# Where moving tiles begin in memory, relative to the weights, in a two-layer encoder kernel

## The chip, the cores and the metric

The kernel runs on one core of a Trainium2 chip. The metric is the device time of one execution in microseconds (us). Each number of "times" below is the median of several executions.

## The reference

The reference is a two-layer encoder over 512 tokens of width 1024. Each layer has a gated feed-forward block (2816 hidden channels), a mixer and a second feed-forward block. The even layer's mixer is differential attention beside neighbourhood attention. The odd layer's mixer is a linear recurrence beside latent attention. Cut to what the change touches:

```python
def swiglu(x, wg, wu, wd):
    return (jax.nn.silu(x @ wg) * (x @ wu)) @ wd

for l in range(DEPTH):                     # DEPTH = 2
    x = x + 0.5 * swiglu(rmsnorm(x, ffn1_norm[l]), ffn1_wg[l], ffn1_wu[l], ffn1_wd[l])
    h = rmsnorm(x, mix_norm[l])
    ...                                    # x = x + even_mixer(h, ...) or odd_mixer(h, ...)
    x = x + 0.5 * swiglu(rmsnorm(x, ffn2_norm[l]), ffn2_wg[l], ffn2_wu[l], ffn2_wd[l])
return rmsnorm(x, final_norm)
```

## The kernel before

Channels lie on the 128 partitions and tokens along the free dimension. Every float32 operand of a large matmul is kept as a high part and a low part of type float32r (`wh`/`wl` for weights, `xgh`/`xgl`, `tmh`/`tml`, `ash`/`asl` and so on for activations), and `three` (L357 to L361) issues three matmuls for each product: high by high (L359), high weights by low activations (L360), low weights by high activations (L361). Each one loads 128 columns of weights (512 bytes per partition) and then streams a moving tile of 256 or 512 columns. The profile names them `ps<-moving,weights`.

Weights arrive as 161 units of 128x2048 (1 MB) in order. SP's queue loads them into two buffers `raw`; ScalarE rounds them to `wh` (`split_hi`, `left_hi`), VectorE subtracts to get `wl` (`split_lo`, `left_lo`).

There are four feed-forward blocks. Each has three parts in order:

- The first three pairs of weight units are projected up plainly (`ffn_up_pe`): moving tiles of 512 columns, the rows of `xgh` and `xgl`.
- The other eight pairs (RP = 8) go through a Strassen-Winograd scheme: `prods_pe` runs one round for each pair, with 14 products (`STEPS`, 7 for the gate and 7 for the up weights). A product is four k-steps of `three`, so 12 matmuls with moving tiles of 256 columns. Eight products of a round stream sums of activation quadrants from `tmh`/`tml`; six stream the quadrants B11, B21 and B22 themselves, which lie in `xgh`/`xgl`, where `right` (L503) finds them: rows 2048 bytes apart, half a row each. VectorE forms weight sums (`left_sum`) and low parts five products ahead, ScalarE the high parts six ahead; `copy_act` and `comb_dve` take the products out of PSUM. The quadrants are written by `right_hi` and `right_lo` before the first round.
- The way down (`down_pe`, `down_last_pe`): 11 units of 48 matmuls, moving tiles of 512 columns, from `ash`/`asl` for even units and from the first part of `tmh`/`tml` for odd ones (`a_part`). The last unit of the last block (`final_pe`) streams halves of 256 columns.

The mixers use the same helper with tiles of their own. Of these the text below names `mxh`/`mxl`, `knh`/`knl` (attention outputs and keys), `cqh`/`cql` (latent queries), `uh`/`ul` (recurrence input), `dTh`/`dTl` and `bTh`/`bTl` (turned probabilities).

Where a tensor lies follows from the order of the `sb(...)` calls: the allocator lays one behind the other, each rounded up to 32 bytes, and an `ExitStack` that is closed gives its place back. `x`, `xgh`, `xgl`, `raw`, `wh` and `wl` have sizes that are multiples of 16384 bytes per partition, and `rB`, `sqt`, `acc`, `ones` and `ident` are multiples of 512. Then come `gain` (224 bytes), `cvec` (192) and `small` (544), together 960 bytes, that is 64 short of a multiple of 256. So `xgh`, `xgl`, `wh` and `wl` all begin at the same place modulo 256 bytes (and modulo 512), and each tensor from `a32` on (`tmh`, `tml`, `ash`, `asl`, `mxh`, `mxl`, `knh`, `knl`, `uh`, `ul`, `bTh`, `vbh`, ...) begins 64 bytes before such a place. The 48 bytes of `xcp_end` and its rounding bring `qrh`, `krh`, `cqh`, `cql`, `dTh` and `dTl` back to the weights' place. "Phase" below is the start of a tile less the start of the weights, modulo 256 bytes unless it says 512.

Of the kernel before, what the change touches and what calls it, by code (L numbers as in the profile page):

```python
# [24 lines left out]
F32 = mybir.dt.float32  # L25
F32R = mybir.dt.float32r

P = 128
SEQ, D, FF = 512, 1024, 2816
# [23 lines left out]
HALF = SEQ // 2  # L53
# [4 lines left out]
B11, B21, B22 = range(4, 7)  # L58
# [6 lines left out]
def build_trunk(nc, xT, units, gains, consts, colvec, lamvec, rpb, ident_d, perm_d, rope_a, rope_d, masks_d, last_gain, out):  # L65
    ctx = ExitStack()
    with ctx:
# [3 lines left out]
        def sb(name, shape, dt=F32, stack=ctx):  # L71
            return stack.enter_context(nc.sbuf_tensor(name, shape, dt))
# [4 lines left out]
        xgh = sb("xgh", [P, KD, SEQ], F32R, xg_mem)  # L77
        xgl = sb("xgl", [P, KD, SEQ], F32R, xg_mem)
# [11 lines left out]
        gain = sb("gain", [P, 7 * KD])  # L90
        cvec = sb("cvec", [P, 48])
        small = sb("small", [P, 136])


        ffn_mem = ExitStack()
        a32 = sb("a32", [P, NF, SEQ], F32, ffn_mem)
        tmh = sb("tmh", [P, 4, 4, HALF], F32R, ffn_mem)
        tml = sb("tml", [P, 4, 4, HALF], F32R, ffn_mem)
        tg = sb("tg", [P, 2, SEQ], F32, ffn_mem)
        sg = sb("sg", [P, 2, SEQ], F32, ffn_mem)  # L100
        mc = sb("mc", [P, 2, 3, HALF], F32, ffn_mem)
        sum_mem = ExitStack()
        ws = sb("ws", [P, 4, SEQ], F32, sum_mem)
        sum_mem.close()
        ash = sb("ash", [P, 2, SEQ], F32R, ffn_mem)
        asl = sb("asl", [P, 2, SEQ], F32R, ffn_mem)
        xn = a32[:, 14:22, :]
# [3 lines left out]
        even_mem = ExitStack()  # L111
# [32 lines left out]


        pN = sb("pN", [P, 2, 5 * P], F32, even_mem)
        bTh = sb("bTh", [P, 2, 3, 2 * P], F32R, even_mem)
        bTl = sb("bTl", [P, 2, 3, 2 * P], F32R, even_mem)

        bm = sb("bm", [P, 2, 8, 8, WIN], F32, even_mem)  # L150
        qb32 = sb("qb32", [P, 2, SEQ], F32, even_mem)
        mxl = sb("mxl", [P, 4, SEQ], F32R, even_mem)

        sB = sqt[:, :, :].rearrange("p s (h k) -> p s h k", h=2)
# [2 lines left out]
        odd_mem = ExitStack()  # L157
# [11 lines left out]
        rg_mem.close()  # L169
        knh = sb("knh", [P, 4, SEQ], F32R, odd_mem)  # L170
        knl = sb("knl", [P, 4, SEQ], F32R, odd_mem)
        sb("xcp_end", [P, 12], F32, odd_mem)
        qrh = sb("qrh", [P, 2, SEQ], F32R, odd_mem)
        qrl = sb("qrl", [P, 2, SEQ], F32R, odd_mem)
        krh = sb("krh", [P, 2, SEQ], F32R, odd_mem)
# [327 lines left out]
        def right(b, k):  # L503

            if b < B11:
                return tmh[:, b, k, :], tml[:, b, k, :]
            rows, cols = {B11: (k, slice(0, HALF)), B21: (4 + k, slice(0, HALF)), B22: (4 + k, slice(HALF, SEQ))}[b]
            return xgh[:, rows, cols], xgl[:, rows, cols]

        def left_count(f, r, j):  # L510

# [172 lines left out]
        def right_part(i):  # L684

            rows, cols = ((slice(0, 4), slice(0, HALF)), (slice(4, 8), slice(0, HALF)), (slice(4, 8), slice(HALF, SEQ)))[i]
            return xgh[:, rows, cols], xgl[:, rows, cols], xn[:, rows, cols]

        def sums_hi(act, f, t):
            act.wait_ge(s_sum, (4 + 8 * RP) * f + (1, 3, 3, 4)[t])  # L690
# [6 lines left out]
        def right_hi(act, f, B, i):  # L697
            if i == 0:
                act.wait_ge(xg_free, f + 1)
            else:  # L700
                act.wait_ge(w_half, 2 * (B + 2 * NS))
            h, _, x32 = right_part(i)
            nc.scalar.activation(h, x32, ACT.Copy).then_inc(s_hi, 1)

        def right_lo(dve, f, i):
            dve.wait_ge(s_hi, (7 + 12 * RP) * f + 9 + i)
            h, l, x32 = right_part(i)
            nc.vector.tensor_tensor(l, x32, h.bitcast(F32), ALU.subtract).then_inc(s_lo, 1)  # L708
# [2 lines left out]

        def a_part(i, k2):

            return (ash[:, k2, :], asl[:, k2, :]) if i % 2 == 0 else (tmh[:, 0, 2 * k2:2 * k2 + 2, :], tml[:, 0, 2 * k2:2 * k2 + 2, :])

        def a_tile(i, k2, j=0):
            a = a32[:, bass.ds(2 * i + 4 * j + k2, 1), :]
            return a if i % 2 == 0 else a.rearrange("p o (a b) -> p (o a) b", a=2)

        def a_hi_act(act, f, i, j=0):  # L720

            for k2 in range(2):
                act.wait_ge(a32_done, 22 * f + 2 * i + 4 * j + k2 + 1)
                if i == 0 and k2 == 0 and isinstance(j, int):
                    act.wait_ge(s_lo, left_count(f, RP - 1, 12))
                nc.scalar.activation(a_part(i, k2)[0], a_tile(i, k2, j), ACT.Copy).then_inc(a_hi, 1)

        def a_lo_dve(dve, f, i, j=0):
            for k2 in range(2):
                dve.wait_ge(a_hi, 22 * f + 2 * i + 4 * j + k2 + 1)  # L730
                h, l = a_part(i, k2)
                nc.vector.tensor_tensor(l, a_tile(i, k2, j), h.bitcast(F32), ALU.subtract).then_inc(a_lo, 1)
# [2014 lines left out]
```

## Time and profile before

| | us |
|---|---|
| median of 3 runs | 1916.97 |
| lowest and highest of them | 1916.32, 1918.15 |
| span of the profiled execution, first to last instruction | 1912.0 |
| TensorE (PE) matmul busy | 1878.0 |
| VectorE (DVE) busy | 1305.9 |
| ScalarE (ACT) busy | 920.3 |
| GpSimd (POOL) busy | 222.7 |

The profile is of one execution. The time of a run is some 5 us more than the span of the profiled execution, for what lies outside the first and last instruction. In its rows L12 is line 12 of the kernel; PE is TensorE's matmul and PEld its weight load. Matmuls are pipelined: a matmul's own duration overlaps those of its neighbours, so what a stream of them costs is the distance from one start to the next, and that is read from the timeline, by the first and the last start and the number between.

### The profile page before, as it was taken

How to read it: one execution, taken by the hardware profiler on the slowest of the kernel's cores; microseconds unless marked ns; L12 is line 12 of the kernel's file. 1: busy time of each engine (PE TensorE's matmuls, PEld its weight loads, DVE VectorE, ACT ScalarE, POOL GpSimd, SP SyncE). 2: the span in 40 equal slices, each digit the busy share in tenths (PEclk: the TensorE clock that was granted, in tenths of full speed). 3: DMA queues.
4: the chain of work that ended last, by engine and by line, in shares of the span. 5: the costliest groups of instructions: out<-in, count | busy, mean ns of one | idle time of the engine just before them, and what ended most of it. 6: DMA issues, size and time to landing. Idle time of an engine off the chain costs nothing.

```text
span 1912.0 us, 31629 instructions
## 1 busy us (share of the span) xinstructions
PE 1878.0 (98%) x11410; PEld 1640.7 (86%) x11410; DVE 1305.9 (68%) x1921; ACT 920.3 (48%) x1589; POOL 222.7 (12%) x205
## 2 busy tenths in 40 slices
PE   8999999999999999999999999999999999999998
PEld 6899988778888889997888999888776788999887
DVE  7899843567656679983357989435796677999434
ACT  5455532427556445552243555333487543555323
POOL 0100000210233210000021000001146221000001
PEclk9999999999999999999999999999999999999999
DMA  5233332222211323333222232322321022333331
GB/s 179 69 109 110 112 107 99 92 89 55 91 45 47 104 71 111 102 117 111 88 88 89 89 121 98 132 88 88 103 86 45 23 69 86 111 110 108 112 105 60
DMA packets 36718, 177.72 MB, mean 93 GB/s; under 512 B 12560, under 2 KB 14096, under 8 KB 16160
## 3 DMA queue, kind: packets, MB, share of 16 engines
q1 hardware_dynamic: 34496, 173.24, 26.8%
q10 hardware_dynamic: 1952, 2.85, 0.5%
q8 instruction: 50, 0.82, 0.2%
q0 software_dynamic: 192, 0.59, 0.1%
q14 instruction: 28, 0.23, 0.0%
HBM read 174.56 MB, written 2.10 MB: 92 GB/s over the span
## 4 chain that ended last, share of the span: by engine, by line
PE 90%; DVE 4%; ACT 3%; issue 1%; DMA 1%; POOL 0%; ACTq 0%; POOLq 0%; DVEq 0%
PE ps L359 29%; PE ps L361 28%; PE ps L360 28%; PE ps L1690 1%; DVE wl L287 1%; ACT wh L283 1%; PE ps L1713 1%; PE ps L1222 1%; PE ps L1294 1%; DMA raw<-in_units 1%; DVE u L2503 0%; PE ps L1421 0%; PE ps L1284 0%; PE ps L1204 0%; DVE xgl L412 0%
## 5 line engine op out<-in xcount | busy, mean ns | idle before, releaser
L359 PE MATMUL ps<-xgh,wh 128*128 128x256 f32 (+1 forms) x1472 | 495.7, 337 | 9.7 <-DVE xgl L708 3.9
L361 PE MATMUL ps<-xgh,wl 128*128 128x256 f32 (+1 forms) x1472 | 490.9, 334 | 0.0
L360 PE MATMUL ps<-xgl,wh 128*128 128x256 f32 (+1 forms) x1472 | 489.9, 333 | 0.0
L287 DVE TENSOR_TENSOR wl<-raw,wh 128x2048 fp32r<-128x2048 f32 (+1 forms) x92 | 212.7, 2312 | 351.6 <-ACT wh L283 351.4
L359 PE MATMUL ps<-tmh,wh 128*128 128x256 f32 (+1 forms) x1344 | 411.0, 306 | 0.0
L360 PE MATMUL ps<-tml,wh 128*128 128x256 f32 (+1 forms) x1344 | 410.1, 305 | 0.0
L361 PE MATMUL ps<-tmh,wl 128*128 128x256 f32 (+1 forms) x1344 | 409.6, 305 | 0.0
L283 ACT ACTIVATE wh<-raw 128x2048 fp32r<-128x2048 f32 (+1 forms) x92 | 174.6, 1898 | 358.1 <-PE ps L361 356.9
L359 PEld LDWEIGHTS ps<-xgh,wh 128*128 128x128 f32 x1472 | 278.0, 189 | 42.6 <-issue 5.3
L360 PEld LDWEIGHTS ps<-xgl,wh 128*128 128x128 f32 x1472 | 278.1, 189 | 29.5 <-issue 2.2
L361 PEld LDWEIGHTS ps<-xgh,wl 128*128 128x128 f32 x1472 | 278.1, 189 | 27.8
L359 PEld LDWEIGHTS ps<-tmh,wh 128*128 128x128 f32 x1344 | 252.9, 188 | 14.6
L360 PEld LDWEIGHTS ps<-tml,wh 128*128 128x128 f32 x1344 | 252.9, 188 | 14.5
L361 PEld LDWEIGHTS ps<-tmh,wl 128*128 128x128 f32 x1344 | 252.6, 188 | 14.5
L581 DVE TENSOR_TENSOR wl<-ws,wh 128x512 fp32r<-128x512 f32 x256 | 175.1, 685 | 22.5 <-ACT wh L570 22.5
L570 ACT ACTIVATE wh<-ws 128x512 fp32r<-128x512 f32 x256 | 156.8, 624 | 33.6 <-PE ps L361 17.3
L605 ACT ACTIVATE mc<-ps 128x256 f32<-128x256 f32 x192 | 73.2, 381 | 189.5 <-PE ps L361 189.5
L446 POOL TENSOR_TENSOR acc<-acc,sqt 128x512 f32<-128x512 f32 x35 | 52.4, 1497 | 929.4 <-ACT sqt L435 925.5
L359 PE MATMUL ps<-ash,wh 128*128 128x512 f32 (+1 forms) x400 | 155.5, 389 | 1.8 <-DVE wl L287 1.8
L361 PE MATMUL ps<-ash,wl 128*128 128x512 f32 (+1 forms) x400 | 154.5, 386 | 0.0
L360 PE MATMUL ps<-asl,wh 128*128 128x512 f32 (+1 forms) x400 | 154.5, 386 | 0.0
L581 DVE TENSOR_TENSOR wl<-raw,wh 128x512 fp32r<-128x512 f32 x192 | 131.2, 685 | 0.0
(318 smaller groups left out, 2654.1 us busy)
## 6 DMA issues: line engine op xcount, KB each, us to landing
raw<-in_units SPq DMA_DIRECT2D x160, 1024.0 KB, 5.0
out<-xg SPq DMA_DIRECT2D x4, 512.0 KB, 2.6
relb<-in_rpb SPq DMA_DIRECT2D x64, 24.0 KB, 2.2
x<-in_xT ACTq DMA_DIRECT2D x2, 512.0 KB, 6.9
x<-in_xT SPq DMA_DIRECT2D x2, 512.0 KB, 7.6
raw<-in_units SPq DMA_DIRECT2D x2, 256.0 KB, 5.6
raw<-in_units ACTq DMA_DIRECT2D x2, 256.0 KB, 9.5
xg<-in_last_gain ACTq DMA_DIRECT2D x1, 512.0 KB, 3.7
```

The costliest lines, as they stand in the source:

```text
L283: nc.scalar.activation(wh[:, c % 2, 0:n], raw[:, c % 2, 0:n], ACT.Copy).then_inc(w_hi, 1)
L287: nc.vector.tensor_tensor(wl[:, c % 2, 0:n], raw[:, c % 2, 0:n], wh[:, c % 2, 0:n].bitcast(F32), ALU.subtract).then_inc(w_lo, 1)
L359: nc.tensor.matmul(dst, lh, rh, start=first, stop=False, skip_group_check=onto)
L360: nc.tensor.matmul(dst, lh, rl, start=False, stop=False, skip_group_check=onto)
L361: return nc.tensor.matmul(dst, ll, rh, start=False, stop=last, skip_group_check=onto)
L446: nc.gpsimd.tensor_tensor(acc[:, :], acc[:, :], sqt[:, b % 2, :], ALU.add).then_inc(sq_sum, 1)
L570: ins = nc.scalar.activation(slot(wh, B, j), operand(B, j), ACT.Copy)
L581: ins = nc.vector.tensor_tensor(slot(wl, B, j), operand(B, j), slot(wh, B, j).bitcast(F32), ALU.subtract)
L605: nc.scalar.activation(mc[:, x_, (A11, S2, S1).index(a), :], ps[:, 4 * x_, 0:HALF], ACT.Copy).then_inc(s_copy, 1)
L1222: mm = nc.tensor.matmul(ps[:, b + m, :], qb[r, a, t * P:(t + 1) * P], kb[r, a, :], start=s == 0, stop=s == 2)
L1294: mm = nc.tensor.matmul(ps[:, 6 + u % 2, 0:P], aT_of(aT, u)[:, k, :], va[:, k, a * P:(a + 1) * P], start=k == 0, stop=k == TT - 1)
L1690: mm = nc.tensor.matmul(ps[:, mla_bank(i) + t, :], q[:, t * P:(t + 1) * P], k, start=half == 0 and s == 0, stop=half == 1 and s == 2)
```

## The change

Filler tensors that nothing reads or writes shift what is allocated behind them, and two sets of operand tiles are placed differently:

- `phase` (64 bytes) before `a32`: everything from `a32` on moves 64 bytes up, to phase 0.
- `tm_phase` (192 bytes) keeps `tmh` and `tml` at phase -64. Both get 256 bytes more, so that `tmh` is at +192 and `tml` at -64 modulo 512. The two-row pieces that the odd units of the way down stream are now `tah` and `tal`, 64 bytes into `tmh` and `tml`, at phase 0.
- `ash_phase` (64 bytes) brings `ash` and `asl` to phase 0 (256 bytes off modulo 512).
- `bT_phase` (192 bytes) keeps `bTh`/`bTl` at phase -64; `mxl_phase` (64 bytes) brings `mxl` to 0; `xcp_end` grows by 192 bytes so that what follows keeps phase 0.
- `right_tiles`: the quadrants B11, B22 and B21 lie packed one behind the other in `xgh` and `xgl` from 64 bytes on, each k-step 1024 bytes after the one before (so at phase +64), instead of in half rows 2048 bytes apart at phase 0. `right`, `right_part`, `right_hi` and `right_lo` go by it.

```diff
         small = sb("small", [P, 136])
+        sb("phase", [P, 16])
         ffn_mem = ExitStack()
         a32 = sb("a32", [P, NF, SEQ], F32, ffn_mem)
-        tmh = sb("tmh", [P, 4, 4, HALF], F32R, ffn_mem)
-        tml = sb("tml", [P, 4, 4, HALF], F32R, ffn_mem)
+        sb("tm_phase", [P, 48], F32, ffn_mem)
+        tmh_mem = sb("tmh", [P, 4 * 4 * HALF + 64], F32R, ffn_mem)
+        tml_mem = sb("tml", [P, 4 * 4 * HALF + 64], F32R, ffn_mem)
+        tmh, tml = (m[:, 0:16 * HALF].rearrange("p (t k n) -> p t k n", t=4, k=4) for m in (tmh_mem, tml_mem))
+
+        tah, tal = (m[:, 16:16 + 2 * SEQ].rearrange("p (k n) -> p k n", k=2) for m in (tmh_mem, tml_mem))
         tg = sb("tg", [P, 2, SEQ], F32, ffn_mem)
         sg = sb("sg", [P, 2, SEQ], F32, ffn_mem)
         mc = sb("mc", [P, 2, 3, HALF], F32, ffn_mem)
+        sb("ash_phase", [P, 16], F32, ffn_mem)
...
         pN = sb("pN", [P, 2, 5 * P], F32, even_mem)
+        sb("bT_phase", [P, 48], F32, even_mem)
         bTh = sb("bTh", [P, 2, 3, 2 * P], F32R, even_mem)
...
         qb32 = sb("qb32", [P, 2, SEQ], F32, even_mem)
+        sb("mxl_phase", [P, 16], F32, even_mem)
         mxl = sb("mxl", [P, 4, SEQ], F32R, even_mem)
...
-        sb("xcp_end", [P, 12], F32, odd_mem)
+        sb("xcp_end", [P, 60], F32, odd_mem)
...
             if b < B11:
                 return tmh[:, b, k, :], tml[:, b, k, :]
-            rows, cols = {B11: (k, slice(0, HALF)), B21: (4 + k, slice(0, HALF)), B22: (4 + k, slice(HALF, SEQ))}[b]
-            return xgh[:, rows, cols], xgl[:, rows, cols]
+            i = (B11, B21, B22).index(b)
+            return right_tiles(xgh, i)[:, k, :], right_tiles(xgl, i)[:, k, :]
+
+        def right_tiles(buf, i):
+
+            o = 16 + (0, 8, 4)[i] * HALF
+            return buf[:, :, :].rearrange("p k s -> p (k s)")[:, o:o + 4 * HALF].rearrange("p (k n) -> p k n", k=4)
...
-            return xgh[:, rows, cols], xgl[:, rows, cols], xn[:, rows, cols]
+            return right_tiles(xgh, i), right_tiles(xgl, i), xn[:, rows, cols]
...
-            return (ash[:, k2, :], asl[:, k2, :]) if i % 2 == 0 else (tmh[:, 0, 2 * k2:2 * k2 + 2, :], tml[:, 0, 2 * k2:2 * k2 + 2, :])
+            return (ash[:, k2, :], asl[:, k2, :]) if i % 2 == 0 else (tah[:, k2, :], tal[:, k2, :])
...
-            a = a32[:, bass.ds(2 * i + 4 * j + k2, 1), :]
-            return a if i % 2 == 0 else a.rearrange("p o (a b) -> p (o a) b", a=2)
+            return a32[:, bass.ds(2 * i + 4 * j + k2, 1), :]
```

## Rows read from the trace of the kernel before

**Rows 1.** The page: busy time of each engine, and the chain that ended last, by engine.
```profile
PE 1878.0 (98%) x11410; PEld 1640.7 (86%) x11410; DVE 1305.9 (68%) x1921; ACT 920.3 (48%) x1589; POOL 222.7 (12%) x205
PE 90%; DVE 4%; ACT 3%; issue 1%; DMA 1%; POOL 0%; ACTq 0%; POOLq 0%; DVEq 0%
```

**Rows 2.** Groups by line and shape, PE: xcount | busy us, mean ns | idle before.
```profile
L360 PE MATMUL ps<-tml,wh 128*128 128x256 f32 x1024 | 283.5, 277 | 0.0
...
L360 PE MATMUL ps<-xgl,wh 128*128 128x512 f32 x704 | 274.0, 389 | 0.0
...
L360 PE MATMUL ps<-xgl,wh 128*128 128x256 f32 x768 | 215.9, 281 | 0.0
...
L360 PE MATMUL ps<-asl,wh 128*128 128x512 f32 x368 | 145.5, 395 | 0.0
```

**Rows 3.** Timeline of PE over one round: start us, duration us; products' first matmuls.
```profile
158.68 0.28 PE L359 MATMUL ps<-xgh,wh 128*128 128x256 f32 x1
...
160.10 0.28 PE L359 MATMUL ps<-xgh,wh 128*128 128x256 f32 x1
...
161.54 0.29 PE L359 MATMUL ps<-tmh,wh 128*128 128x256 f32 x1
...
162.91 0.28 PE L359 MATMUL ps<-tmh,wh 128*128 128x256 f32 x1
...
165.63 0.28 PE L359 MATMUL ps<-xgh,wh 128*128 128x256 f32 x1
...
178.19 0.28 PE L359 MATMUL ps<-xgh,wh 128*128 128x256 f32 x1
```

**Rows 4.** Timeline of PE, projection up, first block (108 matmuls from start to start).
```profile
49.94 0.39 PE L359 MATMUL ps<-xgh,wh 128*128 128x512 f32 x1
...
74.42 0.39 PE L359 MATMUL ps<-xgh,wh 128*128 128x512 f32 x1
```

**Rows 5.** Timeline of PE, one unit of the way down (48 matmuls).
```profile
338.27 0.39 PE L359 MATMUL ps<-tmh,wh 128*128 128x512 f32 x1
...
349.47 0.39 PE L359 MATMUL ps<-ash,wh 128*128 128x512 f32 x1
```

**Rows 6.** Timeline of PE, odd mixer: turned probabilities (8 matmuls), output projection (9).
```profile
1447.38 0.28 PE L359 MATMUL ps<-dTh,xgh 128*128 128x256 f32 x1
...
1448.34 0.28 PE L361 MATMUL ps<-dTh,xgl 128*128 128x256 f32 x1
...
1508.23 0.39 PE L361 MATMUL ps<-knh,wl 128*128 128x512 f32 x1
...
1510.33 0.39 PE L361 MATMUL ps<-knh,wl 128*128 128x512 f32 x1
```

**Rows 7.** Timeline of PE, the last unit's first halves (48 matmuls from start to start).
```profile
1889.78 0.28 PE L359 MATMUL ps<-ash,wh 128*128 128x256 f32 x1
...
1895.43 0.28 PE L359 MATMUL ps<-ash,wh 128*128 128x256 f32 x1
```

**Rows 8.** Busy us by engine, two stretches: rounds, and the way down.
```profile
core 0: us, PE busy (x) PEld busy (x) DVE busy (x) ACT busy (x) POOL busy (x), PEclk, DMA share, GB/s
120.00:140.00 20.00, 20.00 (x175) 20.00 (x174) 18.14 (x34) 10.96 (x22) 0.00 (x0) 1.00 0.31 105
...
280.00:300.00 20.00, 20.00 (x87) 16.11 (x86) 6.99 (x6) 5.91 (x6) 0.00 (x0) 1.00 0.18 60
```

**Rows 9.** Waits from 119.64 to 236 us (six rounds): us in total, times, longest.
```profile
DVE a L626 <- PE ps L361: 6.1, 7, 1.2
DVE wl L581 <- ACT wh L570: 4.1, 6, 0.7
...
DVE tg L626 <- PE ps L361: 1.8, 6, 0.3
```

**Rows 10.** Timeline of PE where the rounds end and the way down begins.
```profile
236.64 0.28 PE L361 MATMUL ps<-tmh,wl 128*128 128x256 f32 x1
237.36 0.50 PE L359 MATMUL ps<-ash,wh 128*128 128x512 f32 x1 [0.44 <-DVE wl L287]
```

**Rows 11.** The page's costliest group: what ended PE's idle time before it.
```profile
L359 PE MATMUL ps<-xgh,wh 128*128 128x256 f32 (+1 forms) x1472 | 495.7, 337 | 9.7 <-DVE xgl L708 3.9
```

## The prediction

> **What bounds the kernel now.** I read the page first. PE is busy for 1878.0 of 1912.0 us and holds 90% of the chain that ended last [rows 1], so the end is set by how fast PE gets through its 11410 matmuls, and every nanosecond between two starts counts. Then I read what a matmul costs by shape. Its own duration is no price, because matmuls overlap, but it gives a first sign: tiles of one and the same shape differ by buffer. 256 columns take 277 ns from `tml` and 281 from `xgl`; 512 columns take 389 from `xgl` and 395 from `asl` [rows 2]. The order is reversed between the shapes, so it is no property of a buffer alone.
>
> The timeline gives the prices. In the projection up (512 columns, phase 0) 108 matmuls take 74.42 - 49.94 = 24.48 us, 226.7 ns each [rows 4]. On the way down (512 columns, phase -64) 48 take 349.47 - 338.27 = 11.20 us, 233.3 ns each [rows 5]. In a round (256 columns) the product at phase 0 that follows another such takes 161.54 - 160.10 = 1.44 us for 12, 120 ns each, and two products in a row at phase -64 take 165.63 - 162.91 = 2.72 us for 24, 113.3 ns each [rows 3]. All these streams run without idle time, at a granted clock of 1.00, the 2.4 GHz level [rows 8]. Further tiles confirm the two classes: `dTh` (256 columns, phase 0) takes 0.96 us for 8, 120 ns, and `knh` (512 columns, phase -64) 2.10 us for 9, 233.3 ns [rows 6]. `dTh` has k-steps of 1024 bytes, as `tmh` has, and is still slow: it is the phase that the two classes share, not the distance of the rows. One row doesn't fit: the last unit's halves (256 columns of `ash`, phase -64) take 5.65 us for 48, 117.7 ns [rows 7]. I keep it as a bound.
>
> So with the weights, a 512-column tile wants phase 0 and a 256-column one phase -64, and 6.7 ns is the difference both ways. Before the change, two large sets are each on the wrong side: the way down, and the six products of a round that stream B11, B21 and B22.
>
> **The way down.** Units with 512-column tiles: 11 in each of three blocks and 10 in the last, 43. At the projection's price a unit takes 48 x 226.7 = 10.88 us instead of 11.20, so 0.32 less; 43 x 0.32 = 13.8 us. Nothing else bounds this stretch: DVE is busy 6.99 and ACT 5.91 of 20 us, and the DMA share is 0.18 there against 0.31 in the rounds [rows 8]. The unit of 1 MB every 10.9 us is slower than the rounds' one each 9.8 us (two in a round of 19.51 us) [rows 3], so the loads keep up. Bounds for the part: nothing (the tiles stay at 233.3) and 13.8. I take 13.8, since shape, weights and order of the projection's matmuls are the same and only the place differs.
>
> **The rounds.** A round takes 178.19 - 158.68 = 19.51 us for 14 products [rows 3]. If all 14 ran as the two measured ones at phase -64, 1.36 us each, it would take 19.04: 0.47 less. That includes the price of changing over between the classes (the first product after two slow ones takes 1.37 [rows 3]). For 32 rounds this is 15.0 us. From it go: in the first round of each block PE stands before the second product until the low part of B21 is ready (`xgl` L708, 3.9 us in all four blocks [rows 11]), so what the first product gains, 0.06 to 0.08, is lost, 0.3 in all; and at the end of the last round PE waits for the way down's first `wl`, 237.36 - 236.64 = 0.72 us from start to start [rows 10]. That chain (ACT then DVE, whole unit) starts when PE leaves the weights of the 11th product, so the three products behind it gain nothing, about 0.1 a block, 0.4 in all. That leaves 14.3 us.
>
> What is not shown anywhere is a tile at phase +64, where the change puts the quadrants. The nearest rows on one side are phase -64, equally far from the weights' place (113.3), on the other phase 0 (120). I take 113.3, because a shift of one 64-byte step is what both have in common and because the k-steps become 1024 bytes as in `tmh`; the bounds are 14.3 us and nothing. With the 117.7 of the halves [rows 7] it would be 2304 x 2.3 = 5.3 us. Below nothing I allow one further step of 6.7 ns, 2304 x 6.7 = 15.4 us lost, since the classes seen are one such step apart.
>
> Is there a second bound behind PE in a round? DVE is busy 18.14 of 20 us [rows 8], so 17.7 of a round's 19.51, against 19.04 wanted. It also stands 6.1 + 1.8 us behind PE and 4.1 behind ACT in six rounds [rows 9], 2.0 a round, of which the 1.3 behind PE give way when PE gets faster. 19.51 - 1.3 = 18.2 is under 19.04. DVE fits, with 0.8 to spare, and PE waits for no left operand now.
>
> `right_hi` and `right_lo` write as many elements as before into packed tiles; I cost that at nothing, and if it were one instruction slower PE's wait of about 1 us a block would show it at once [rows 11].
>
> **The mixers.** `mxh`/`mxl` and `knh`/`knl` (96 matmuls each in the output projections) and `uh`/`ul` (48) go from phase -64 to 0: 240 x 6.6 = 1.6 us if PE is the bound there. Some of them fill gaps between attention steps, so I take 0.8 and bounds of 0 and 1.6. `bTh`/`bTl` stay where they are and their weights move, so 96 matmuls of 256 columns go from phase 0 to -64: at most 0.6. The last unit's 96 halves go to phase 0, 117.7 to 120: 0.2 lost. Together 0.8.
>
> **The sum.** 13.8 + 14.3 + 0.8 = 28.9 us. Against the profiled execution: 1912.0 - 28.9 = 1883.1. The median of the runs is 5 us over that span, so 1916.97 - 28.9 = 1888.1 us, ratio 0.985.
>
> **A rule that speaks against it.** The rows say that the same matmul with the same kind of weights costs 226.7 or 233.3 ns by where its moving tile lies [rows 4, 5]. The Trainium skill, "TensorE: Matmul & The Clock Gate", section "Step-by-step: what each phase is for", says that the moving operand and the weight load have independent read ports, so that loading the next weights doesn't slow the running matmul; by that the place couldn't matter and the time would stay at 1917. It is the fourth rival below. This trace disagrees as far as it can: two sizes, reversed in sign, each in several buffers.
>
> **Rivals.**
> 1. The quadrants gain nothing at +64: the two sides of the weights' place are not alike. Then only 13.8 + 0.8 remain: 1902.4 us. For it: no row is at +64. Against it: nothing but symmetry.
> 2. The way down doesn't gain, since modulo 512 bytes `ash`, `asl` and `tah` are 256 off the weights and not at 0 as `xgh` is, and a weight tile is 512 bytes long. Only 14.3 + 0.8: 1901.9 us.
> 3. Slower: the period is 512 bytes, and `tmh` moves from -64 to +192 within it. `tmh` is the moving tile in two of three matmuls of eight products, 32 x 8 x 8 = 2048 matmuls. If each goes from 113.3 to 120, 13.7 us are lost; with the way down unchanged for rival 2's reason and the quadrants unchanged too, 1917.0 + 13.7 = 1930.7 us. It decides as soon as a product from `tmh` takes over 1.42 us. For it: every tile measured keeps the same phase modulo 512 as modulo 256, so the trace can't tell the two. Against it: nothing seen.
> 4. Nothing happens, 1916 to 1918 us: what differs between the stretches is the work beside PE (DVE 18.14 against 6.99 us of 20 [rows 8]) and not the place. Against it: `knh`, in the midst of attention, costs what the way down costs, and within a round the price changes with the tile at once [rows 3, 6].
> 5. DVE becomes the bound in a round after all, and half of the rounds' gain is lost: 1895.3 us.
>
> **How the numbers follow.** Forecast 0.60, rival 1 0.13, rival 2 0.08, rival 3 0.06, rival 4 0.07, rival 5 0.06. The predicted time is the forecast's, 1888. Its own range is 1884 to 1892 (mixers at either bound, a few tenths in each stage). The range 1882 to 1904 takes in rivals 1, 2 and 5, 0.87 in all, less some for errors of size. The low end allows +64 to be better than -64 by 2.6 ns a matmul. Faster by over 0.2% (3.8 us, about what a measurement of this kernel can tell from none): 0.60 + 0.13 + 0.08 + 0.06 = 0.87. Same 0.07, slower 0.06.
>
> **What would show it.** On the timeline after: a unit of the way down takes 10.88 us; a product from `xgh` takes 1.36 and a round 19.04; a product from `tmh` stays at 1.36; the projection up stays at 226.7 ns. Products from `xgh` at 1.44 mean rival 1, a unit at 11.20 rival 2, products from `tmh` above 1.36 rival 3, PE waiting for `wl` L581 within a round rival 5. The prediction is wrong if the place acts with a longer period than 256 bytes, or if +64 and -64 differ.

## The result, and the profile after

| | before | after |
|---|---|---|
| median, us (4 runs each, side by side) | 1917.56 | 1906.07 |
| lowest to highest | 1916.32 to 1918.47 | 1901.87 to 1907.75 |
| span of the profiled execution | 1912.0 | 1904.0 |

The ratio is 0.9939, with a 95% interval of 0.9927 to 0.9951. The kernel got faster by 11.5 us, and the forecast was 28.9. The time lies 2 us above the upper end of the range. The runs of the changed kernel are also further apart (5.9 us) than those of before (2.2 us). A run's time is 1.8 us over its own span (1905.84 and 1904.0), not some 5 as said ahead of the prediction: the rest of those 5 is that the profiled execution of the kernel before was itself some 3 us shorter than its timed runs.

PE is still what sets the end. These are the page's line of PE and its line of the chain, which answer to [rows 1]:

```profile
PE 1870.8 (98%) x11410; PEld 1647.6 (87%) x11410; DVE 1308.3 (69%) x1921; ACT 920.9 (48%) x1589; POOL 222.8 (12%) x205
...
PE 91%; DVE 4%; ACT 2%; issue 1%; DMA 1%; POOL 0%; ACTq 0%; POOLq 0%; DVEq 0%
```

The groups by shape (count | busy us, mean ns of one | idle before) answer to [rows 2]:

```profile
L368 PE MATMUL ps<-tml,wh 128*128 128x256 f32 x1024 | 286.6, 280 | 0.0
...
L368 PE MATMUL ps<-xgl,wh 128*128 128x256 f32 x768 | 214.6, 279 | 0.0
...
L369 PE MATMUL ps<-ash,wl 128*128 128x512 f32 x368 | 143.2, 389 | 0.0
```

The way down went where it should, from 395 to 389 ns. The quadrants from `xgl` went only from 281 to 279. And `tml`, which was not to change, rose from 277 to 280. So this view already says that the missing gain sits in the rounds: one kind of tile gained too little there, and the other lost.

The timeline gives the prices (start us, duration us; the first matmuls of products, 12 matmuls apart unless said). A round of the second block, answering to [rows 3]:

```profile
742.37 0.28 PE L367 MATMUL ps<-xgh,wh 128*128 128x256 f32 x1
...
743.79 0.28 PE L367 MATMUL ps<-xgh,wh 128*128 128x256 f32 x1
...
745.20 0.28 PE L367 MATMUL ps<-tmh,wh 128*128 128x256 f32 x1
...
748.03 0.28 PE L367 MATMUL ps<-tmh,wh 128*128 128x256 f32 x1
...
762.16 0.28 PE L367 MATMUL ps<-xgh,wh 128*128 128x256 f32 x1
```

The second `xgh` product takes 745.20 - 743.79 = 1.41 us, and two `tmh` products 748.03 - 745.20 = 2.83. That is 117.8 ns a matmul for both. The round takes 762.16 - 742.37 = 19.79 us, where [rows 3] had 19.51. The same stretch in the third block:

```profile
1087.84 0.28 PE L367 MATMUL ps<-xgh,wh 128*128 128x256 f32 x1
...
1089.25 0.28 PE L367 MATMUL ps<-xgh,wh 128*128 128x256 f32 x1
...
1090.66 0.28 PE L367 MATMUL ps<-tmh,wh 128*128 128x256 f32 x1
...
1093.39 0.28 PE L367 MATMUL ps<-tmh,wh 128*128 128x256 f32 x1
...
1107.22 0.28 PE L367 MATMUL ps<-xgh,wh 128*128 128x256 f32 x1
```

Here `xgh` costs 1.41 again, but two `tmh` products take 2.73 us, 113.8 ns a matmul, and the round 19.38. Every address is the same as in the second block. So the place of a tile can't be all that sets its price: **`tmh` at -64 has two prices, 113.3 and 117.8 ns, and something else chooses**. Blocks 1, 2 and 4 are of the slow kind and block 3 of the other.

The quadrants at +64 have a second price too, though it shows only briefly. In the first round of blocks 1 and 3 PE stops for 1 us before the second product (B21), and behind the stop that product runs at 113.6 ns (here 11 matmuls in 1.25 us, block 3); in blocks 2 and 4 it runs at 117.8.

```profile
1050.41 0.28 PE L368 MATMUL ps<-xgl,wh 128*128 128x256 f32 x1
...
1051.66 0.28 PE L367 MATMUL ps<-tmh,wh 128*128 128x256 f32 x1
```

A unit of the way down (48 matmuls), answering to [rows 5]:

```profile
337.30 0.39 PE L367 MATMUL ps<-tmh,wh 128*128 128x512 f32 x1
...
348.18 0.39 PE L367 MATMUL ps<-ash,wh 128*128 128x512 f32 x1
```

A unit takes 10.88 us, 226.7 ns a matmul, where it took 233.3. In the odd mixer's output projection, which answers to [rows 6], 9 matmuls from `knh` take 2.05 us (1501.89 to 1503.94), 227.8 ns each. The projection up starts its 108 matmuls at 49.94 and ends them at 74.42, as in [rows 4].

**Where the span's 8.0 us come from.** The way down of a block went from 123.07 to 119.59 us in three blocks and from 111.87 to 108.71 in the last: 13.6 saved. The eight rounds of a block went from 158.1 or 158.2 us to 160.06, 160.09, 157.25 and 160.09: 4.8 lost. The mixers and the rest lost 0.8 between them. -13.6 + 4.8 + 0.8 = -8.0.

What the mixers lost is the granted clock. In the odd mixer of the changed kernel it fell to 0.50, the 1.2 GHz level, for 3.4 us (the columns are those of [rows 8]):

```profile
1370.00:1378.70 8.70, 5.05 (x21) 3.54 (x20) 8.60 (x9) 7.32 (x10) 2.86 (x3) 1.00 0.10 19
1378.70:1382.10 3.40, 3.40 (x10) 2.66 (x9) 3.40 (x2) 2.06 (x4) 2.48 (x2) 0.50 0.64 267
```

Before it fell PE was busy for 5.05 of 8.70 us. The kernel before has the same work there, PE busy for 5.09 of 8.70 us, and kept 1.00. The kernels run for this study let one read what such a fall costs. The stretch of the odd mixer, from the last matmul of the way down to the next block's first round, takes 286.5 us at 1.00 throughout (the way down alone, below), 288.1 or 288.2 with one fall of 3.4 us, and 289.0 with one of 6.8 us. That of the even mixer takes 342.7 to 342.8 at 1.00, 344.4 with 3.4 us at 0.50, 345.8 to 346.3 with 6.8 us, and 347.7 with 10.2 us. So a fall of 3.4 us costs about 1.6 us, as much as some of the differences looked for here. Below, the rounds and the way down are therefore compared by themselves: in them the clock stood at 1.00 in every profiled execution.

The same falls probably make up most of the 3.5 us by which the medians moved more than the spans: the profiled execution of the kernel before had none (mean clock 0.999), and its later timed runs have 0.995 to 0.997. They are not all of the spread of the changed kernel's runs, since 1901.87 and 1906.29 us both have 0.997. A block that changes from the slow to the fast kind is worth 2.8 us (160.09 - 157.25), and how many of the four do so in an execution would account for the rest; only the profiled execution shows which did.

### The profile page after: what moved, and what is told of

Same layout as the page of the kernel before. It is cut to its first block, busy times and chain, and to the rows that moved or that the text cites. A ratio compares the mean times of both kernels' runs of the same rounds, so it can differ in the third digit from the quotient of the medians.

```text
span 1904.0 us, 31629 instructions
## 1 busy us (share of the span) xinstructions
PE 1870.8 (98%) x11410; PEld 1647.6 (87%) x11410; DVE 1308.3 (69%) x1921; ACT 920.9 (48%) x1589; POOL 222.8 (12%) x205
## 4 chain that ended last, share of the span: by engine, by line
PE 91%; DVE 4%; ACT 2%; issue 1%; DMA 1%; POOL 0%; ACTq 0%; POOLq 0%; DVEq 0%
PE ps L367 29%; PE ps L369 28%; PE ps L368 28%; PE ps L1702 1%; DVE wl L295 1%; ACT wh L291 1%; PE ps L1725 1%; PE ps L1234 1%; PE ps L1306 1%; DMA raw<-in_units 1%; DVE u L2515 0%; PE ps L1433 0%; PE ps L1296 0%; PE ps L1216 0%; DVE xgl L420 0%
## 5 line engine op out<-in xcount | busy, mean ns | idle before, releaser
L367 PE MATMUL ps<-xgh,wh 128*128 128x256 f32 (+1 forms) x1472 | 494.1, 336 | 8.9 <-DVE xgl L721 4.0
L367 PE MATMUL ps<-tmh,wh 128*128 128x256 f32 (+1 forms) x1344 | 410.8, 306 | 0.0
L367 PEld LDWEIGHTS ps<-xgh,wh 128*128 128x128 f32 x1472 | 276.4, 188 | 41.9 <-issue 5.5
L367 PEld LDWEIGHTS ps<-tmh,wh 128*128 128x128 f32 x1344 | 252.4, 188 | 12.4
L618 ACT ACTIVATE mc<-ps 128x256 f32<-128x256 f32 x192 | 73.4, 382 | 195.6 <-PE ps L369 195.6
L367 PE MATMUL ps<-ash,wh 128*128 128x512 f32 (+1 forms) x400 | 153.2, 383 | 1.6 <-DVE wl L295 1.6
```

Of the source, the lines that this page charges most:

```text
L367: nc.tensor.matmul(dst, lh, rh, start=first, stop=False, skip_group_check=onto)
L618: nc.scalar.activation(mc[:, x_, (A11, S2, S1).index(a), :], ps[:, 4 * x_, 0:HALF], ACT.Copy).then_inc(s_copy, 1)
```

## The experiments

First I asked which part of the change costs, then what chooses between the two prices, and last whether the gain can be had. "Start to start" is meant throughout. Each experiment is an edit of the changed kernel, except for two kernels of nothing but matmuls. The comparison is always with the kernel before on the same chip.

### The way down alone

```diff
-            i = (B11, B21, B22).index(b)
-            return right_tiles(xgh, i)[:, k, :], right_tiles(xgl, i)[:, k, :]
+            rows, cols = {B11: (k, slice(0, HALF)), B21: (4 + k, slice(0, HALF)), B22: (4 + k, slice(HALF, SEQ))}[b]
+            return xgh[:, rows, cols], xgl[:, rows, cols]
```

The quadrants go back to half rows at phase 0, in `right` and in `right_part`; all else stays as changed.

> The change without its quadrant part: B11, B21 and B22 stay in half rows 2048 bytes apart at phase 0; the rest as changed (ash, tah, mxl and so on at 0, tmh at +192 modulo 512). Theory A (the rounds of the changed kernel are slow because the quadrants at +64 run at 117.8 ns and the tmh products behind them stay at that rate): tmh products back at 1.36 us, a round at 19.5, a unit down at 10.88, total about 1903. Theory B (tmh products are slow because tmh moved to +192 modulo 512): tmh products stay near 1.41 us, a round goes to about 19.9, total about 1915.

Measured: 1903.91 us (1902.50 to 1904.18), ratio 0.9927 (0.9910 to 0.9944), span 1900.7. A round takes 19.52 us in all four blocks. The timeline of one:

```profile
746.10 0.29 PE L367 MATMUL ps<-tmh,wh 128*128 128x256 f32 x1
...
748.83 0.28 PE L367 MATMUL ps<-tmh,wh 128*128 128x256 f32 x1
```

The second `xgh` product is back at 1.45 us (744.65 to 746.10) and `tmh` at 2.73 for two, 113.8 ns, though `tmh` lies where the change put it. So the loss of the rounds comes with the quadrants at +64. The other half of the change, alone, is at least as fast as the whole (1903.9 against 1906.1): its rounds take 4.9 us less in all, and its odd mixer, at a clock of 1.00, 0.8 less than before, while the even mixer had a fall of 6.8 us.

### tmh back at -64 modulo 512

```diff
-        sb("tm_phase", [P, 48], F32, ffn_mem)
-        tmh_mem = sb("tmh", [P, 4 * 4 * HALF + 64], F32R, ffn_mem)
-        tml_mem = sb("tml", [P, 4 * 4 * HALF + 64], F32R, ffn_mem)
+        sb("tm_phase", [P, 112], F32, ffn_mem)
+        tmh_mem = sb("tmh", [P, 4 * 4 * HALF], F32R, ffn_mem)
+        tml_mem = sb("tml", [P, 4 * 4 * HALF], F32R, ffn_mem)
```

> The changed kernel with tmh and tml both at -64 modulo 512 as before the change (filler of 448 bytes, no extra 256 bytes); quadrants still packed at +64. Theory A: rounds stay at 19.8 us, or flip to 19.4 in single blocks. Theory B: tmh products return to 1.36 us in every block and a round is 19.4 us or less, total about 1900.

Measured: 1909.35 us (one run), span 1907.6, a round 19.79 us in all four blocks. On the timeline one `tmh` product:

```profile
746.49 0.28 PE L367 MATMUL ps<-tmh,wh 128*128 128x256 f32 x1
...
747.91 0.28 PE L367 MATMUL ps<-tmh,wh 128*128 128x256 f32 x1
```

1.42 us, with `tmh` where it was before modulo 512. The period of 512 bytes, rival 3's cause, is not what slowed it. The round shown is one of the steady ones. In the first round of blocks 1 to 3 the `tmh` products run at 113.3 up to the eighth product; then PE starts the ninth one late, 205 ns behind the matmul ahead of it instead of 113, and from there on all run at 117.8.

### The quadrants at -64

```diff
-            o = 16 + (0, 8, 4)[i] * HALF
+            o = 48 + (0, 8, 4)[i] * HALF
```

> The changed kernel with the quadrants packed from 192 bytes on, so at phase -64 (+192 modulo 512) instead of +64. Theory A: all 14 products at 1.36 us, a round 19.04, total 1906 less 32 x 0.75 = 24 us less, about 1884. Theory B: with both sets at +192 modulo 512 nothing gets better, a round stays at 19.8 us, total 1906.

Measured: 1911.78 us (1909.83 to 1912.00), ratio 0.9963 (0.9949 to 0.9977), span 1910.0. This was the largest miss of the study: all 14 products now lie where [rows 3] has 113.3 ns, and from the second round on all run at 117.8. One round of the second block:

```profile
745.61 0.28 PE L367 MATMUL ps<-xgh,wh 128*128 128x256 f32 x1
...
765.39 0.28 PE L367 MATMUL ps<-xgh,wh 128*128 128x256 f32 x1
```

The rows are one round, 168 matmuls, apart: 19.78 us, 117.7 ns each. So +64 is not needed for the slow price. But the stream isn't slow from its start. The first round of the third block, from the third product to the ninth:

```profile
1054.91 0.28 PE L367 MATMUL ps<-tmh,wh 128*128 128x256 f32 x1
...
1061.71 0.28 PE L367 MATMUL ps<-tmh,wh 128*128 128x256 f32 x1
...
1062.96 0.28 PE L369 MATMUL ps<-tmh,wl 128*128 128x256 f32 x1
1063.32 0.36 PE L367 MATMUL ps<-tmh,wh 128*128 128x256 f32 x1
```

The five products of the first two rows take 6.80 us for 60 matmuls, 113.3 ns each, what was expected of all. Then PE starts the ninth product 0.36 us behind the matmul ahead of it, and from there on the block runs at 117.8. Blocks 1 and 4 do the same; block 2 is slow already behind the stop before its second product. So a stream keeps the price that it has, a stop of PE can change it, and without a product at phase 0 nothing brought it back. A product at 0 costs 120 itself, but the products behind it run at 113.3. I had read a cost of place where the chip shows a state that a stream keeps.

The kernel before shows the same change and its repair. In the first round of its blocks 1 to 3 the ninth product, at -64 and started late, runs at 117.3 ns (11 matmuls in 1.29 us), and behind the next product, B21 at phase 0, the stream is back at 113.3:

```profile
91.85 0.28 PE L360 MATMUL ps<-tml,wh 128*128 128x256 f32 x1
...
93.14 0.28 PE L359 MATMUL ps<-xgh,wh 128*128 128x256 f32 x1
```

### Matmuls alone: the map of places

Only matmuls of one kind after another, no other engine at work beside them; the outputs are not the reference's. The inner loops:

```python
for before in (0, 64, 448):
    for p in PHASES:                 # 0, 32, ... 480
        product(before, 256, 2)      # 24 matmuls at one phase
        product(p, 256, 4)           # 48 at the next
```

and the same with 512 columns, behind 0 and 64.

> A kernel of matmuls alone, the reference's work left out: two buffers of weights, and 16 moving buffers that begin 0, 32, 64 ... 480 bytes after the weights' place modulo 512. Streams of 48 matmuls of 256 columns at each phase behind 24 at phase 0, then behind 24 at +64, then behind 24 at +448 (-64), and streams of 512 columns (36) behind 24 at phase 0 and at +64. Theory A: 256 columns cost 120 ns at 0, 117.8 at +64, 113.3 at -64 behind phase 0, but 117.8 at -64 behind +64; 512 columns 226.7 at 0 and 233.3 at -64. Theory B: 113.3 at 448 but 117.8 at 192, whatever goes before.

Measured in one execution, ns per matmul over the second half of each stream:

| phase, bytes | 256 columns, behind 0 | behind +64 | behind -64 | 512 columns, behind 0 | behind +64 |
|---|---|---|---|---|---|
| 0 | 120.0 | 120.0 | 120.0 | 226.7 | 226.7 |
| 32 | 117.8 | 116.7 | 116.7 | 233.4 | 233.2 |
| 64 | 117.8 | 117.8 | 117.8 | 228.9 | 228.7 |
| 96 | 120.0 | 120.0 | 120.0 | 233.2 | 233.5 |
| 128 | 118.6 | 118.6 | 118.8 | 233.6 | 232.0 |
| 160 | 117.3 | 117.2 | 117.4 | 234.5 | 234.1 |
| 192 (-64) | **113.3** | **117.8** | **113.3** | 233.3 | 233.5 |
| 224 | 118.3 | 118.3 | 118.3 | 233.3 | 233.3 |

The phases from 256 to 480 give the same again. Rows of the timeline: 24 matmuls at 192 behind +64, and 15 at 448 behind a stream at 480.

```profile
257.55 0.28 PE L72 MATMUL ps<-m,wh 128*128 128x256 f32 x1
...
260.37 0.28 PE L72 MATMUL ps<-m,wh 128*128 128x256 f32 x1
...
337.97 0.28 PE L72 MATMUL ps<-m,wh 128*128 128x256 f32 x1
...
339.67 0.28 PE L72 MATMUL ps<-m,wh 128*128 128x256 f32 x1
```

They read 117.5 and 113.3 ns. Four things follow. The period is 256 bytes. The steady price at +64 is 117.8 and not 113.3, in a stream with no neighbours of another kind. Of eight places one, -64, has two prices far apart at 256 columns: 113.3 behind 0 or -64, 117.8 behind +64 (at 32 the prices are 117.8 and 116.7). And a matmul at phase 0 is not the only thing that leads to 113.3. Before the stream of the last two rows, one at -64 ran at 117.8, one of 24 at +64 and one of 48 at 480 followed, and behind these it runs at 113.3 with no stop and nothing at phase 0 between. Since nothing ran beside PE, rival 4 falls too.

In the map the weights never move, so it can't tell the place itself from the place less that of the weights. One tile of the whole kernel can: `bTh` and `bTl` lie at the same place modulo 256 bytes before and after, and only their weights `vbh`/`vbl` move, from the same place to 64 bytes above it. Three matmuls at the end of a stream of six, before (L359) and after (L367), then the next one's start:

```profile
563.47 0.28 PE L359 MATMUL ps<-bTh,vbh 128*128 128x256 f32 x1
...
563.83 0.22 PE L359 MATMUL ps<-bTh,vbh 128*128 128x128 f32 x1
...
561.89 0.28 PE L367 MATMUL ps<-bTh,vbh 128*128 128x256 f32 x1
...
562.23 0.22 PE L367 MATMUL ps<-bTh,vbh 128*128 128x128 f32 x1
```

That is 120 ns before and 113.3 after; over all 16 such streams the median of the last two intervals is 119 before and 114 after (in the last kernel with a later silu, below, 117, as if these streams had the other price of -64). These are short streams, and no run moved the weights in a long one.

### Matmuls alone: what chooses at -64

```python
for n in (1, 2, 3, 4, 6, 9, 12, 24):
    run(64, 256, 24); run(0, 256, n); run(448, 256, 48)
```

Then streams at -64 behind 512 columns at phase 0, with and without a stop of PE between, and 600 at -64 in a row. The outputs are not the reference's.

> Matmuls alone again, the reference's work left out; moving buffers at 0 (ma), +64 (mb) and -64 (mc) from the weights' place. Streams of 48 at -64 behind 1, 2, 3, 4, 6, 9, 12 and 24 matmuls at phase 0, themselves behind 24 at +64; streams at -64 behind a stop of PE; streams of 256 columns behind 512 columns; and 600 matmuls at -64 in a row. Theory A: from some small number of matmuls at phase 0 on the stream behind runs at 113.3 ns, below it at 117.8; a long stream keeps its rate; a stop of PE loses it. Rival C: the rate behind doesn't depend on that number.

Measured in one execution: behind +64 and **one** matmul at phase 0 the stream at -64 runs at 113.3 after at most 12 matmuls, and so it does with each of the eight values of n. 600 in a row keep 113.3 to the end. Directly behind 512 columns at phase 0 it runs at 117.8 (4 of 4); if one matmul of 256 columns at phase 0 and a stop of PE stand between the two, at 113.3 (2 of 2). In the rows `mb` is at +64, `ma` at 0 and `mc` at -64. The first is the single matmul at phase 0, the sixth the first one behind the stop; between 45.04 and 49.12, 173.74 and 177.98, and 218.81 and 222.89 lie 36 matmuls each.

```profile
43.53 0.29 PE L84 MATMUL ps<-ma,wh 128*128 128x256 f32 x1
...
45.04 0.39 PE L84 MATMUL ps<-mc,wh 128*128 128x256 f32 x2
...
49.12 0.40 PE L84 MATMUL ps<-mb,wh 128*128 128x256 f32 x2
...
173.74 0.40 PE L84 MATMUL ps<-mc,wh 128*128 128x256 f32 x2
...
177.98 0.39 PE L84 MATMUL ps<-ma,wh 128*128 128x512 f32 x1
...
217.32 0.50 PE L84 MATMUL ps<-mc,wh 128*128 128x256 f32 x2 [0.34 <-ACT res L63]
...
218.81 0.39 PE L84 MATMUL ps<-mc,wh 128*128 128x256 f32 x2
...
222.89 0.39 PE L84 MATMUL ps<-ma,wh 128*128 128x512 f32 x1
```

(49.12 - 45.04) / 36 = 113.3 behind the seed; (177.98 - 173.74) / 36 = 117.8 straight behind 512 columns; (222.89 - 218.81) / 36 = 113.3 behind 512 columns and a stop of 0.34 us. One case doesn't fit a simple "what ran just before": -64, then +64, then -64 came back to 113.3 here (4 of 4) with nothing at phase 0 between, where the map had 117.8 behind a +64 that stood behind another place. A stream at +64 seems to hand on what it found.

This case also takes much from the series of eight. In seven of them the +64 stands behind a stream at -64 that ran at 113.3, so that the stream might have come back without the matmul at phase 0. Only n = 1, which stands behind +64 and 512 columns, could have shown it to be needed, and a run with none there is missing. And each stop in this kernel stands behind a matmul of 256 columns at phase 0, so they don't show what a stop does by itself. In the whole kernel a stop goes either way, as the next experiments show.

### One seed of matmuls in a block

The quadrants at -64 as above, and 12 extra matmuls at phase 0 into a bank that nobody reads, once in each block:

```diff
+            if first and j == 1:
+                for k in range(4):
+                    three(ps[:, 7, 0:HALF], lh[:, k * P:(k + 1) * P], ll[:, k * P:(k + 1) * P],
+                          xgh[:, 7, 0:HALF], xgl[:, 7, 0:HALF], k == 0, k == 3)
```

> The kernel with all 14 products at phase -64 (e3_quadrants_minus64), and in the first round of each block, before the second product, 12 more matmuls at phase 0 whose result nobody reads (48 added matmuls in all, 1.4 us a block). Theory A: all rounds behind them run at 1.36 us a product, 19.04 a round, total about 1904 - 14 + 6 = 1894 to 1896, unless the end of a loop's body undoes the rate. Rival C: rounds stay at 19.8, total 1912 + 6 = 1918.

Measured: 1906.40 us (1901.81 to 1909.45), ratio 0.9947 (0.9931 to 0.9964), span 1900.0. In block 1 a round takes 19.04 to 19.09 us, which is what the prediction wanted of all: 12 matmuls at the start carry the price through seven rounds and a half; in the eighth round it is lost at the ninth product. In blocks 2 and 4 it is 19.27, and block 3 falls back to 19.79 within its rounds. A late start of the ninth product stands behind both, the same that ends the fast stretch with the quadrants at -64. This is PE, with the ninth product starting at 771.65:

```profile
771.44 0.28 PE L369 MATMUL ps<-tmh,wl 128*128 128x256 f32 x1
771.65 0.39 PE L367 MATMUL ps<-tmh,wh 128*128 128x256 f32 x1
```

and ACT just before it:

```profile
770.17 0.64 ACT L628 ACTIVATE sg<-tg 128x512 f32<-128x512 f32 x1 [1.60 <-DVE tg L643]
...
771.24 0.36 ACT L622 ACTIVATE mc<-ps 128x256 f32<-128x256 f32 x1
```

The ninth product starts 0.21 us after the matmul ahead of it, instead of 0.11, and the matmul behind its first comes 0.23 us later. The ninth product accumulates onto the bank that ACT's copy (L622) reads out first (`s_copy`), and that copy stands behind a silu that waited for DVE (L643), and behind a rounding. It ends at 771.60; PE starts at 771.65. After such a stop the stream mostly finds 113.3 again, at a cost of two long matmuls; in the third round of block 3, started 0.29 us behind the matmul ahead of it, it came out at 117.8 and stayed there.

### A seed in every round, for nothing

Instead of extra matmuls, one quadrant stays at phase 0, where its product costs 120 ns but leaves 113.3 behind it. First B11, in the first product of each half:

```diff
-            o = 16 + (0, 8, 4)[i] * HALF
+            o = (0, 48, 48)[i] + (0, 8, 4)[i] * HALF
```

> The changed kernel with B11 packed at phase 0 and B21 and B22 at phase -64 (12 of 14 products of a round at -64, the 1st and the 7th at 0). Theory A (a stream at -64 has two steady rates, 113.3 and 117.8 ns, keeps the one it is in, and a stream at phase 0 sets it to 113.3): 10 products at 1.36 us, 2 at 1.42 to 1.44, 2 changing over at 1.38, a round 19.2, total about 1904 - 10 = 1894. Rival C (a change of place is costly in itself, and the quadrants' packing is what slows them): the products at -64 stay at 1.41, a round 19.8, total 1911.

Measured: 1896.76 us (1895.08 to 1898.99), ratio 0.9889 (0.9872 to 0.9905). A round takes 19.20 us in block 1, and 19.2 to 19.6 in the others, again with late starts of the ninth product. All four blocks' eight rounds now take 155.8 to 156.9 us, and none stays slow. The products at -64 still come out at 117.8 at times: in blocks 2 to 4 behind the stop of 1 us before the second product, although B11 at phase 0 stands just ahead of that stop, and in single rounds behind the ninth product. Each time the next product of B11, with no stop behind it, brings 113.3 back.

Then B21 instead:

```diff
+            o = (48, 64, 48)[i] + (0, 8, 4)[i] * HALF
```

> As e6_b11_at_0, but B21 is the quadrant at phase 0 (the 2nd and the 10th product) and B11 and B22 are at -64. In e6 and e7 PE now and then stops before the 9th product and the stream behind it then runs at 113.3 or at 117.8 ns. Theory A: with the 10th product at phase 0 a lost rate is won back at once, a round is 19.2 to 19.3 in all blocks, total 1894 to 1896. Rival D (what is left in the blocks is PE's stop itself): as e6, 1897.

Measured: 1897.90 us (1893.90 to 1898.75), ratio 0.9890 (0.9873 to 0.9906), span 1895.3. Block 1 has 19.20 again and the others 19.33 to 19.47. So it made no difference that the runs can tell which quadrant seeds. The stop has the same cause: ACT's silu (L624) starts at 768.04 after 1.52 us of waiting for DVE, the copy (L618) behind it at 769.11, and PE's ninth product at 769.52.

### The same with the copy ahead of the silu

```diff
-                if j == 5:
+                if j == 6:
                     silu_act(act, f, r, 0)
```

One step later on ACT, the silu stands behind the copy of step 6 instead of ahead of it.

> As e8_b21_at_0, and ScalarE applies the first silu of a round after it has copied the 7th product out of PSUM, not before. The 9th product accumulates onto the bank that this copy reads, so PE's stop before it should be this copy, which stands behind a silu that waits for VectorE. Rival D: the stop is gone and a round is 19.2 in all four blocks, 2 to 4 us less than e8. If it is another wait, nothing changes.

Measured: **1892.47 us** (1890.77 to 1892.84), ratio 0.9866 (0.9850 to 0.9883), span 1889.0. The runs are within 2.1 us. ACT in the same place:

```profile
765.70 0.39 ACT L618 ACTIVATE mc<-ps 128x256 f32<-128x256 f32 x1 [1.29 <-PE ps L369]
765.98 0.63 ACT L624 ACTIVATE sg<-tg 128x512 f32<-128x512 f32 x1
```

The copy now waits for PE's seventh product alone, and PE runs through. No ninth product starts late any more and none comes out at 117.8, where the kernel above, with the same places, had both in blocks 2 to 4. That shows that the late start is what makes the ninth product slow. It was worth 4.5 us in the rounds (627.0 to 622.5 us for all 32), more than the 2 to 4 expected. Its round, first matmuls of the products B11, B21, `tmh`, and of the next round:

```profile
736.70 0.28 PE L367 MATMUL ps<-xgh,wh 128*128 128x256 f32 x1
...
738.06 0.28 PE L367 MATMUL ps<-xgh,wh 128*128 128x256 f32 x1
...
739.48 0.29 PE L367 MATMUL ps<-tmh,wh 128*128 128x256 f32 x1
...
740.86 0.28 PE L367 MATMUL ps<-tmh,wh 128*128 128x256 f32 x1
...
755.90 0.28 PE L367 MATMUL ps<-xgh,wh 128*128 128x256 f32 x1
```

B11 at -64 takes 1.36 us, B21 at 0 takes 1.42, the first product behind it 1.38, and the round 19.20, in all four blocks (155.62 us for eight). Against the kernel before the rounds save 10.2 us and the way down 13.6. This version beats both kernels. No run has all quadrants at -64 together with the later silu, which might keep 19.04 us a round, so whether the product at phase 0 is still needed there is not shown.

### Packing alone

```diff
-            o = 16 + (0, 8, 4)[i] * HALF
+            o = (0, 8, 4)[i] * HALF
```

> The changed kernel with the quadrants packed as in the change (k-steps of 1024 bytes) but from byte 0 on, so at phase 0. Theory A (only the place modulo 256 counts): products from xgh back at 1.42 to 1.44 us, from tmh at 1.36 to 1.38, a round 19.52, total as e1_way_down_only, 1904. Rival C (the packing slows the rounds): 19.8 a round, 1909 to 1912.

Measured: 1905.04 us (one run), span 1903.2, a round 19.52 in all blocks, as with half rows at the same phase. The packed form costs and gains nothing in a round.

## Why the prediction was wrong, step by step

- **PE bounds the kernel, and start-to-start is the price.** Right. The span moved with PE's streams. But "PE waits for no left operand" isn't all that can hold PE up: the copy of the seventh product holds the ninth one's bank, and in first rounds it made PE start late even before the change (in block 1 0.13 us behind the matmul ahead of it, and the next one another 0.20).
- **The way down, 13.8 us.** Right: a unit takes 10.88 us as forecast, and the stretches together save 13.6. Rival 2 (period 512) is out, by this and by the map.
- **The quadrants at +64, priced at 113.3 by symmetry.** This is the first step that failed. The map has 117.8 there, and so have the rounds but for a single product behind a stop in blocks 1 and 3. At that price the quadrants gain 2304 x 2.2 = 5.1 us and not 14.3: near the 5.3 that the prediction gave as a bound by the halves. I had named the assumption ("nothing but symmetry") and let the forecast rest on it with 0.60.
- **The products from `tmh` stay at 1.36.** This is the second step, and it costs more. 2304 quadrant matmuls gained 2.2 ns (5.1 us), but of 3072 `tmh` and `tml` matmuls three quarters went from 113.3 to 117.8: 2304 x 4.5 = 10.4 us lost. The difference is 5.3, and the rounds' stretches lost 4.8. The forecast treated the price as a property of the tile alone. At -64 it also depends on what ran before, and the change took away the tiles at phase 0 that had brought it back to 113.3 in every round: the slow tiles paid for the fast ones. The runs that show this are the way down alone (quadrants at 0, `tmh` fast), the quadrants at -64 (`tmh` slow, same place), and those with one quadrant back at phase 0 (`tmh` fast again).
- **[Rows 7] was the hint.** The halves of the last unit, at -64, cost 117.7 and not 113.3. I kept the row as a bound for +64, where it happened to give nearly the right number, and did not ask why -64 had two prices. They stand behind the way down's 512 columns (then at -64), and the matmuls alone show 117.8 behind 512 columns at phase 0. The ninth product of the first rounds, shown above, said the same. After the change they are at phase 0, and 48 of them take 120 ns each, as forecast.
- **The mixers, 0.8 us.** Right at an equal clock, by the trace of the way down alone: there the odd mixer went from 287.3 to 286.5 us, and in the changed kernel the even one from 342.83 to 342.71. In the changed kernel the odd mixer took 288.13, 1.6 us more, for the 3.4 us at a granted clock of 0.50. The prediction has no term for the clock in the mixers.
- **The rivals.** Rival 3's sign showed itself, a `tmh` product at 1.41, but its cause is refuted: the period is 256 bytes, and `tmh` put back modulo 512 is as slow. Its deciding point of 1.42 was set wrong: by its own terms a product has eight matmuls at 120 ns and four at 113.3, which is 1.413 us, and twelve at 117.8 are 1.414, so the length of a product couldn't have told the two. Rival 1 (the quadrants gain nothing, 1902.4) came nearest to the time and is wrong in its content, since they do gain 2.2 ns. Rival 4 falls with the matmuls alone. Rival 5 named the right sort of trouble and the wrong place: PE was held up by ACT's copy behind DVE, not by `wl`. In the changed kernel this costs less than 0.1 us at a time, but in block 1 the fast price ended with it. No rival held the mechanism that decided.
- **The range.** It allowed for quadrants that gain nothing or lose, but each case took `tmh` either as untouched or as moved by address.

Why blocks 1, 2 and 4 of the changed kernel are slow and block 3 is not can be followed in its trace. In blocks 2 and 4 the stream runs at 117.8 from the stop before the second product on. In blocks 1 and 3 the eighth product of the first round runs at 113.3. Behind the first matmul of the ninth the next one comes late in both (91.65 to 91.84 and 1060.10 to 1060.28); from there block 1 runs at 117.8 and block 3 at 113.3.

What stays open is what decides at such a stop. Before the second product at -64 it led to 113.3 in three blocks of four with all quadrants at -64, and in one of four with B11 at phase 0 ahead of it. Nor is it shown what in the chip keeps such a state.

## What to carry to other kernels

Where a stream of matmuls has the end to itself, compare start to start between tiles of equal shape, and put 512-column tiles at the weights' place modulo 256 bytes (a unit of 48 gained 0.32 us here). A row that doesn't fit the classes is to be explained before the sum is made, not kept as a bound: here one row at 117.7 said that -64 has two prices. And what a mixture of tiles costs is no sum over their places: make one homogeneous only after measuring that the fast price survives without the slow neighbours, and look for short stops within the stream, since one stop can cost the price of all that follows. Compare the granted clock of each stretch before a small gain is read from it.

## What the runs showed of the hardware

- The price of a matmul depends on where its moving tile starts, modulo 256 bytes: 113.3 to 120 ns at 256 columns, 226.7 to 234.5 at 512, at a granted clock of 1.00, with nothing else running. That it is the place less the weights' place rests on the short streams of `bTh` (120 to 113.3 ns when only the weights moved).
- 256 columns at -64 have two steady prices. 113.3 lasts for 600 matmuls and for seven rounds and more; 117.8 lasted through a whole block. Matmuls of 256 columns at phase 0 directly ahead, with no stop between, led to 113.3 each time. A stop of PE led to either.
- With the granted clock at 0.50 for 3.4 us, a mixer took 1.6 us longer.
- A stop of PE costs more than its length: the first matmul behind it takes about 222 ns and the next ones are also long (120, 117 in the matmuls alone).

The Trainium skill, "TensorE: Matmul & The Clock Gate", section "Wait — 56ns, not 53.3ns?", gives N / 2.4 GHz and about 2.5 ns from start to start once warm, an estimate of 109.2 and 215.8 ns at 256 and 512 columns. No stream here came lower than 113.3 and 226.7; each matmul here has weights of its own to load. The same page, "Step-by-step: what each phase is for", says that loading the next weights doesn't take bandwidth from the running matmul. The map speaks against it as far as time goes: the same loads beside the same matmuls cost up to 6.7 ns (256 columns) and 7.8 ns (512 columns) more by where the moving tile begins. No run here leaves the loads out, so what they cost by themselves is not shown.
